# Which of several semaphore waits an instruction carries: the last one written instead of the first

### What is the reference?

```python
def run_trunk(x, rg_conv_in, rg_h_in, sc_in):
    for i in range(DEPTH):                                   # DEPTH = 2
        hn = _rmsnorm(x, norm_mix_pre[i])
        if i % N_MIXERS == 0:
            m, cb, hT = _rglru_block(hn, ...)                # conv of width 4, gates, scan over time, (hs * gelu(gate)) @ w_out
        else:
            m, cb = _shortconv_block(hn, ...)                # (bg * conv3(cg * v)) @ w_out
        x = x + _rmsnorm(m, norm_mix_post[i])
        f = _swiglu(_rmsnorm(x, norm_ffn_pre[i]), ...)       # (silu(x @ wg) * (x @ wu)) @ wd
        x = x + _rmsnorm(f, norm_ffn_post[i])
```

### What does the change do?

The waits are collected in the order in which the kernel writes them. Before, the instruction carried the first and the rest stood in front; now it carries the last, and those before it stand in front. An instruction with one wait, or with none, is as before. DMA starts do not use this function.

```diff
     def ride(self, make, *args, **kw):
-        for sem, v in self.held[1:]:
+        for sem, v in self.held[:-1]:
             self.e.wait_ge(sem, v)
         ins = make(*args, **kw)
         if self.held:
-            ins._wait_ge(*self.held[0])
+            ins._wait_ge(*self.held[-1])
         self.held = []
         return ins
```

### Where does the old version spend its time?

How to read it: one execution, slowest core, us unless ns; L and a number is a source line. 1 busy time by engine, 2 the same in 40 slices (tenths; PEclk the granted TensorE clock), 3 DMA queues, 4 the chain that set the end, 5 groups by cost and what they waited for, 6 DMA issues and landing times.

```text
span 1514.4 us, 24015 instructions; the slowest of 8 cores (1505.9 to 1514.4 us)
## 1 busy us (share of the span) xinstructions
PE 1451.4 (96%) x9410; PEld 918.6 (61%) x9410; DVE 776.6 (51%) x1362; ACT 733.9 (48%) x1251; POOL 158.7 (10%) x304
## 2 busy tenths in 40 slices
PE   3879999999999999999999899999999999999996
PEld 1445666665666666666666566666666666666664
DVE  3886321576752576522077587783542127853203
ACT  3987212445662596611344476894551134453222
POOL 2011110101011001011010101010101100101100
PEclk9989999999999999999999999999999999999998
DMA  9899793939586639879383968466959736575812
GB/s 171 134 147 153 125 154 48 156 62 164 124 138 107 103 79 180 175 117 153 54 137 53 174 129 140 84 113 131 168 119 162 136 55 109 89 134 90 149 27 89
DMA packets 48354, 183.01 MB, mean 121 GB/s; under 512 B 5360, under 2 KB 5488, under 8 KB 47728
## 3 DMA queue, kind: packets, MB, share of 16 engines
q0 software_dynamic: 43200, 157.31, 64.6%
q1 hardware_dynamic: 5040, 24.16, 4.8%
HBM read 329.58 MB, written 9.14 MB: 224 GB/s over the span
## 4 chain that ended last, share of the span: by engine, by line
PE 87%; DMA 6%; DVE 3%; ACT 2%; issue 1%; POOL 0%; SPq 0%; DVEq 0%; POOLq 0%; ACTq 0%
PE PS L140 87%; DMA WR<-wts 4%; DVE AR L140 1%; DMA Y<-xin 1%; ACT AR L140 1%; DVE Y L140 1%; ACT L140 1%; DVE X L140 1%; DVE HNT L140 1%; ACT SQ L140 1%; ACT RSTD L140 0%; DMA X<-xin 0%; POOL WR L150 0%; DVE SQ L140 0%; DVE G L140 0%
## 5 line engine op out<-in xcount | busy, mean ns | idle before, releaser
L140 PE MATMUL PS<-HNT,WR 128*128 128x355 bf16 (+4 forms) x6144 | 960.7, 316 | 28.5 <-DMA WR<-wts 14.0
L140 PEld LDWEIGHTS PS<-HNT,WR 128*128 128x128 bf16 x6144 | 601.5, 98 | 374.0 <-issue 23.7
L140 PE MATMUL PS<-AR,WR 128*128 128x355 bf16 (+1 forms) x2304 | 360.5, 313 | 1.7 <-ACT AR L140 1.0
L140 DVE TENSOR_TENSOR AR<-SIL,PS 128x355 bf16<-128x355 f32 (+1 forms) x264 | 137.6, 523 | 358.9 <-PE PS L140 325.8
L140 PEld LDWEIGHTS PS<-AR,WR 128*128 128x128 bf16 x2304 | 222.8, 97 | 129.6 <-ACT AR L140 2.0
L150 POOL DMA_DIRECT2D WR<-wts x300 | 158.5, 530 | 1276.6 <-PE PS L140 1248.0
L140 ACT ACTIVATE SIL<-PS 128x355 f32<-128x355 f32 (+1 forms) x264 | 122.2, 466 | 345.2 <-PE PS L140 310.2
L140 ACT ACTIVATE SQ<-PS 128x355 bf16<-128x355 f32 (+1 forms) x192 | 90.6, 472 | 216.5 <-PE PS L140 203.4
L140 DVE TENSOR_TENSOR SQ<-SQ 128x710 bf16<-128x710 bf16 (+3 forms) x112 | 52.7, 473 | 147.7 <-ACT SQ L140 145.9
L140 PE MATMUL PS<-G,WR 128*128 128x355 bf16 (+1 forms) x768 | 123.8, 319 | 4.8 <-ACT AR L140 4.4
L140 ACT ACT_TABLE_LOAD x94 | 120.6, 1283 | 5.9 <-PE PS L140 2.5
(11 more groups left out here) (46 smaller groups left out, 427.8 us busy)
## 6 DMA issues: line engine op xcount, KB each, us to landing
WR<-wts POOLq DMA_DIRECT2D x300, 512.0 KB, 9.8
yout<-X SPq DMA_DIRECT2D x10, 710.0 KB, 11.9
Y<-xin SPq DMA_DIRECT2D x8, 710.0 KB, 9.4
HNT<-xin SPq DMA_DIRECT2D x4, 1420.0 KB, 14.6
X<-xin SPq DMA_DIRECT2D x4, 355.0 KB, 6.1
X<-xin SPq DMA_DIRECT2D x2, 710.0 KB, 14.5
yout<-X SPq DMA_DIRECT2D x4, 355.0 KB, 2.4
ostout<-OST SPq DMA_DIRECT2D x1, 408.0 KB, 2.9
```

What stands on the lines that cost most here:

```text
L140: ins = make(*args, **kw)
```

### How fast was the old version?

| | |
|---|---|
| time, median of 2 runs | 1515.57 us (1513.91 to 1517.22) |
| the profiled execution | 1515.93 us |
| its span, slowest core | 1514.4 us (all cores 1505.9 to 1514.4) |
| TensorE matmuls | 1451.4 us, 96% of the span, x9410 |
| TensorE weight loads | 918.6 us, 61%, x9410 |
| VectorE | 776.6 us, 51%, x1362 |
| ScalarE | 733.9 us, 48%, x1251 |
| GpSimd (issues the weight transfers) | 158.7 us, 10%, x304 |
| granted TensorE clock, mean of the slowest core | 0.988 |
| chain that ended last | TensorE 87%, DMA 6%, VectorE 3%, ScalarE 2%, issue 1% |

### What was expected?

The prediction took TensorE to bound the kernel and summed -1.3 (weight loads) + 0 (40 to 80 us) + 0.1 (the end) = -1.2 us. It forecast 1514 us, 8 times in 10 between 1507 and 1523 us.

### What happened to the run time?

Change in run time: +0.37%.

The kernel with the change takes 1521.15 us (median of 10 runs) against 1515.95 us for the kernel before (9 runs): the ratio is 1.0037, with a 95% interval from 1.0026 to 1.0048. At 1516 us that is 5.6 us more, between 3.9 and 7.3 us. The profiled execution took 1519.77 us, its span on the slowest core, core 4, is 1518.2 us. By it the change costs 5.2 us (95% interval 4.6 to 5.9, against the kernel before as it ran beside the experiments).

A forecast was written before the change was run, and what follows sets the result against it.

The forecast's parts named there:

- TensorE's steady part would not feel the swap: 650 to 750 us: TensorE busy 100.00 of 100 us, its waits normally met early, so the swap costs nothing there.
- it acts only where a wait is already open for TensorE: 200 to 1480 us: the swap matters only at open waits, on TensorE 8.2 us in 13 pauses.
- 1 us either way: 40 to 80 us, chains through ScalarE and VectorE: some late waits ride, others stand alone; entered as 0 in the sum.
- late operand waits, now carried, would give 1.3 us back through earlier weight loads: TensorE, 200 to 1480 us: carried operand waits let weight loads go ahead in 13 pauses, 1.3 us saved.
- the end would be 0.1 us longer: VectorE's last scaling, 1.81 us idle until ScalarE's rstd: its late wait moves in front, about 0.1 us more.
- The bank wait that holds back weight loads, 4% slower: TensorE, every second group of eight matmuls: bank freed just in time, 1576 us; chance 0.05 for slower by over 2%.
- The forecast of a time within 2%: Whole kernel: time within 2% of the kernel before, chance 0.92.
- the forecast of -1.2 us: Whole kernel: sum of the terms, -1.3 + 0 + 0.1 = -1.2 us, under the scatter of the runs before.

### Why was the prediction wrong?

The measured cause of most of the loss: the change puts the late wait of ScalarE's silu, gelu and tanh in front of the table load that those instructions need, and 1.28 us of loading, which before began while that wait was open, now come after it. With the order changed at the ScalarE instructions behind a table load alone, the kernel was 0.35% slower (interval 0.16% to 0.55%); with the whole change it was 0.37% slower (0.26% to 0.48%); with the change everywhere but there, 0.05% (-0.07% to 0.17%). By the mean span of a core these are 4.0, 5.2 and 1.3 us: the loads account for about three quarters, and the cause of the last 1.3 us stays open.

- **That TensorE's steady part would not feel the swap** was right for TensorE's own waits: changed on TensorE alone, the order cost 0.03% (-0.06% to 0.12%). From 650 to 750 us there were 659 matmuls in both traces.
- **That it acts only where a wait is already open for TensorE, 8.2 us from 200 to 1480 us,** was the step that failed. An engine that is not the bottleneck can open new waits. At 912 and 1327 us TensorE had no wait at all before, 0.15 us from matmul to matmul; after the change the spacing was 1.38 and 1.09 us there, because a gelu and a silu, held up by their table loads, gave their PSUM banks back later.
- **That late waits on ScalarE, the silu's for its gate product named among them, come to "1 us either way" from 40 to 80 us and to nothing elsewhere:** this is the term of the sum that was mis-sized. It was put at 0, and the order changed behind the table loads alone measured 4.0 us in the mean span of a core. The wait itself is cheap (at 1329.48 us one that stood alone ends, and the load behind it starts at 1329.51 us), but the order of the waits also decides on which side of them the table load falls. 94 loads at 1283 ns were on the page before, with only 5.9 us of idle time in front of them and 3.03 us of waiting behind one of them at 1325 us; together they say that loads ran under open waits. After the change the idle time in front of them was 31.3 us.
- **That late operand waits, now carried, would give 1.3 us back through earlier weight loads** did not come true: with the order changed on TensorE alone the kernel gained at most 0.06%, 0.9 us. TensorE's wait for the normed input did fall (1.7 us on the slowest core before, 0.2 us after), but on core 5 it fell from 1.4 to 0.3 us with the order changed behind the table loads alone, and was 1.8 us with TensorE changed alone: that gain came with the order behind the table loads. The norm's load near 869 us, which now runs while the norm's wait is open, fits it; alone it was not tried.
- **That the end would be 0.1 us longer:** the last scaling waited 1.75 us for ScalarE, 1.81 us before; nothing to see.
- **The bank wait that holds back weight loads, 4% slower,** did not happen: TensorE changed alone cost at most 0.12%.

The forecast of a time within 2% held; the forecast of -1.2 us did not, and 1521.15 us lies inside the range of 1507 to 1523 us by the range's width and not by the mechanism, which was luck.

The placement agrees with what the Trainium skill says in "ScalarE: Activation LUTs", under "Step-by-step: what each stage is for": the compiler places the load right before the ACTIVATE that needs it. In this trace it stands there literally: behind the waits that are instructions of their own and ahead of the one that the ACTIVATE carries.

### What carries over to other kernels?

When an instruction has several waits and one can ride on it, let the wait that ends last ride if something without that dependence, such as a table load, is put between the waits and the instruction; neither "first written" nor "last written" is a rule for that. Before calling an engine uncritical, look for what it does while it waits (loads with little idle time in front and a wait behind) and ask whether the change ends this, and whose buffer comes free later then. Here ScalarE stood 31.3 us in front of its loads instead of 5.9 us, 25.4 us more, and about 4 us of it reached the end: an idle time is not a loss until the chain shows it.

### What did the hardware show that was not expected?

A table load runs while the wait that the instruction behind it carries is still open, and a wait that stands alone holds it back. In the kernel before, on core 5, the load ahead of a gelu ends at 910.34 + 1.28 = 911.62 us and the gelu waits 1.54 us more for TensorE (timeline of ScalarE):

```profile
910.34 1.28 ACT L140 ACT_TABLE_LOAD   x1
913.16 0.76 ACT L140 ACTIVATE AR<-PS 128x708 f32<-128x708 f32 x1 [1.54 <-PE PS L140]
```

In the kernel after the same load comes behind the wait for TensorE, 3.52 us after the instruction ahead of it, and the next load starts right behind the gelu:

```profile
913.09 1.28 ACT L140 ACT_TABLE_LOAD   x1 [3.52 <-PE PS L140]
914.38 0.76 ACT L140 ACTIVATE AR<-PS 128x708 f32<-128x708 f32 x1
915.16 1.28 ACT L140 ACT_TABLE_LOAD   x1
916.46 0.47 ACT L140 ACTIVATE SIL<-PS 128x355 f32<-128x355 f32 x1
```

The gelu ends at 914.38 + 0.76 = 915.14 us, the next load starts at 915.16 us, and the silu at 916.46 us, 1.30 us later.

The Trainium skill puts a switch, in "ScalarE: Activation LUTs" under "What ACT_TABLE_LOAD costs", at about 1283 ns for the load and about 1380 ns more for a drain. The 1283 ns are this trace's mean; a drain of that size is not seen around these loads, and the measurement decides: a switch costs 1.3 us here.
